# Score products of a recurrent head cut to the keys and queries that each level uses

## The diff under test

For a level of s tokens, the first 64 - s keys of a chunk become the stationary columns and the last 64 - s queries the moving ones; the result goes into the first 64 - s partitions of that chunk's half of the bank and into the last 64 - s positions. What is no longer written is zeroed once in the set-up, in the two banks concerned.

```diff
             dve.wait_ge(sh["kept"], 48)
             dve.memset(qk[:], 0.0)
+            for t in SCORE[0:2]:
+                dve.memset(t[:], 0.0)
...
                         for m in range(NL):
                             for half in range(2):
                                 at = slice((2 * n + half) * CHUNK, (2 * n + half + 1) * CHUNK)
-                                out = SCORE[n % 2][half * CHUNK:(half + 1) * CHUNK, 0:NL * CHUNK].rearrange("p (t l) -> p t l", l=NL)
-                                a, b = (kq[:, m, at], kq[:, m, at]) if m < NL - 1 else (key[:, at], hq[:, h % 2, at])
-                                last = pe.matmul(out[:, :, m], a, b, start=True, stop=True)
+                                s = LEVELS[m] if m < NL - 1 else 0
+                                keys, queries = slice(at.start, at.stop - s), slice(at.start + s, at.stop)
+                                out = SCORE[n % 2][half * CHUNK:(half + 1) * CHUNK - s, 0:NL * CHUNK].rearrange("p (t l) -> p t l", l=NL)
+                                a, b = (kq[:, m, keys], kq[:, m, queries]) if m < NL - 1 else (key[:, keys], hq[:, h % 2, queries])
+                                last = pe.matmul(out[:, s:, m], a, b, start=True, stop=True)
                         last.then_inc(h_sc.sem, 1)
```

## What the kernel has to compute

```python
b = jnp.cumsum(lfc, axis=2)
o_inter = jnp.einsum('bhik,bhkv->bhiv', qc * jnp.exp(b), state)
diff = b[:, :, :, None, :] - b[:, :, None, :, :]
decay = jnp.exp(jnp.where(causal, diff, -jnp.inf))
scores = jnp.einsum('bhik,bhjk,bhijk->bhij', qc, kc, decay)
o_intra = jnp.einsum('bhij,bhjv->bhiv', scores, vc)
```

## Baseline

| | before |
|---|---|
| median time | 2658.15 us |
| time of the profiled execution | 2651.37 us |
| its span | 2649.6 us |
| TensorE busy with matmuls | 2512.9 us (95%) |
| VectorE busy | 1732.5 us (65%) |
| ScalarE busy | 1138.2 us (43%) |
| GpSimd busy | 892.6 us (34%) |
| chain that ended last: TensorE, VectorE, ScalarE | 75%, 11%, 6% |
| of it, score products (line 1656) | 2% |
| first 915 us: TensorE busy, granted clock | 817.36 us, 0.97 |

### One profiled run, no edit

The page is one execution under the profiler, slowest core; times in us unless marked ns, Lnnn a source line. Parts: engine busy times, 40 slices in busy tenths (PEclk is TensorE's granted clock), DMA queues, the critical chain, the costliest instruction groups (busy, mean ns, idle before and its releaser), DMA issues.

```text
span 2649.6 us, 40212 instructions
## 1 busy us (share of the span) xinstructions
PE 2512.9 (95%) x14110; PEld 2028.1 (77%) x14110; DVE 1732.5 (65%) x3014; ACT 1138.2 (43%) x2164; POOL 892.6 (34%) x1018
## 2 busy tenths in 40 slices
PE   7898989899899899989998999999999999999999
PEld 5676767677667677868777888878888888888887
DVE  6678667657766747566656776787666354556665
ACT  5465455555555535644655322342223323323331
POOL 1333100000000055347424766747665222222222
PEclk9999999999999899999999999999999999999999
DMA  4432433343353343164224334323244953444664
GB/s 184 150 115 88 174 118 113 118 163 107 102 186 120 115 166 109 53 241 170 72 94 157 108 131 167 128 96 126 97 137 167 304 167 104 143 133 147 209 187 143
DMA packets 186562, 371.67 MB, mean 140 GB/s; under 512 B 13936, under 2 KB 79984, under 8 KB 183664
## 3 DMA queue, kind: packets, MB, share of 16 engines
q1 hardware_dynamic: 181200, 359.51, 40.6%
q10 hardware_dynamic: 5152, 9.51, 1.0%
HBM read 286.71 MB, written 79.89 MB: 138 GB/s over the span
## 4 chain that ended last, share of the span: by engine, by line
PE 75%; DVE 11%; ACT 6%; issue 5%; DMA 2%; POOL 1%; ACTq 0%; SPq 0%; DVEq 0%; POOLq 0%
PE bank L3264 8%; PE bank L3266 8%; PE bank L3268 8%; PE bank L3244 6%; PE bank L3241 6%; PE bank L3240 6%; PE bank L1573 5%; PE bank L1576 4%; PE bank L1583 4%; PE bank L2189 3%; PE bank L2190 3%; PE bank L2194 3%; PE bank L1656 2%; PE bank L2241 1%; PE bank L2220 1%
## 5 line engine op out<-in xcount | busy, mean ns | idle before, releaser
L478 POOL TENSOR_TENSOR wlo<-raw,whi 128x256 fp32r<-128x256 f32 x372 | 321.3, 895 | 1082.7 <-ACT whi L1180 610.5
L1573 PE MATMUL bank<-hi,whi 128*128 128x512 f32 x704 | 298.8, 424 | 2.7 <-ACT whi L1176 1.3
L1576 PE MATMUL bank<-lo,whi 128*128 128x512 f32 x704 | 283.7, 403 | 0.0
L3264 PE MATMUL bank<-hi,whi 128*128 128x512 f32 x896 | 275.9, 389 | 0.0
L3268 PE MATMUL bank<-hi,wlo 128*128 128x512 f32 x896 | 275.9, 389 | 0.0
L3266 PE MATMUL bank<-lo,whi 128*128 128x512 f32 x896 | 275.9, 389 | 0.0
L3056 DVE TENSOR_TENSOR lo<-h,hi 128x1024 fp32r<-128x1024 f32 x80 | 125.1, 1563 | 172.8 <-ACT hi L2820 172.8
L2751 POOL TENSOR_TENSOR wlo<-h,whi 128x256 fp32r<-128x256 f32 x160 | 126.3, 814 | 300.7 <-ACT whi L2812 300.7
L2189 PE MATMUL bank<-hi,whi 128*128 128x512 f32 x504 | 208.6, 414 | 11.1 <-DVE h L2082 6.4
L2190 PE MATMUL bank<-lo,whi 128*128 128x512 f32 x504 | 197.9, 393 | 0.0
L3264 PEld LDWEIGHTS bank<-hi,whi 128*128 128x128 f32 x896 | 168.2, 188 | 34.9
(11 more groups left out here) (387 smaller groups left out, 5600.3 us busy)
## 6 DMA issues: line engine op xcount, KB each, us to landing
h<-hidden_scratch SPq DMA_DIRECT2D x96, 512.0 KB, 4.1
raw<-w_mix SPq DMA_DIRECT2D x88, 512.0 KB, 4.0
raw<-w_cross SPq DMA_DIRECT2D x64, 512.0 KB, 3.5
raw<-w_mlp SPq DMA_DIRECT2D x64, 512.0 KB, 4.7
wlo<-mixer_lows_scratch SPq DMA_DIRECT2D x60, 512.0 KB, 3.7
hidden_scratch<-hT SPq DMA_DIRECT2D x116, 256.0 KB, 2.1
h<-w_mlp SPq DMA_DIRECT2D x112, 256.0 KB, 2.9
mixer_lows_scratch<-wlo SPq DMA_DIRECT2D x22, 512.0 KB, 2.9
```

Source lines behind the costliest of these rows:

```text
L478: last = pool.tensor_tensor(wlo[:, i, cols], raw[:, i, cols], whi[:, i, cols].bitcast(F32), ALU.subtract)
L1573: pe.matmul(out, w, hi[:, k, :], start=k == 0, stop=False)
L1576: pe.matmul(out, w, lo[:, k, :], start=False, stop=False)
L3264: pe.matmul(down_bank(i)[:], wh[:, cols], xh[:, i % 2, :], start=K == 0, stop=False)
```

## Measured

New time over old: 1.0025, so close to no change.

The kernel became slower: 2664.78 us in the median of 18 runs, against 2658.0 us for 18 runs of the kernel before taken beside it. The ratio is 1.0025, 95% interval [1.0017, 1.0033], so about 6.6 us.

What follows compares the result with a forecast made beforehand. TensorE, working in order, was taken as mostly on the chain in the first 915 us. Saving 7.4 us in 64 score groups, 70% arriving (about 5 us), less clears under 1 us, gave 2653 us, range 2645 to 2664 us.

Steps and rivals of the forecast that it cites:

- if a record's cost follows its columns: Score groups: cutting 63 of 384 columns saves 0.115 us of 0.70 us a group, 7.4 us over 64 groups.
- a fixed cost of a record: Score products on TensorE: if the 29 ns a record are fixed whatever its columns, nothing changes; no separate chance given.
- the 0.115 us of the sum: Predicted saving per score group on TensorE: 63/384 of the 0.70 us that the 24 records of six levels take.
- the losing side: The slower outcome, chance 0.22: tile-shape changes around the 32-column level or odd widths eat the gain, ending near 2664 us.
- two changes of 0.1 us in each of 64 groups: Score groups: the 32-column level makes two stationary-tile shape changes, 13 us in all; slower outcome's chance 0.22.
- odd widths that keep the two halves of a chunk pair from overlapping: Score products: alternative way to the slower side, kernel ending near 2664 us; slower outcome's chance 0.22.
- 13 us lost less 7 us gained: Score groups: 13 us from shape changes or lost overlap against the 7.4 us column saving, ending near 2664 us.
- The clears: Two small clears added in the set-up, the only other thing to grow, put at under 1 us.
- The share that reaches the end: Part of the 7.4 us TensorE saving that shortens the kernel: 70%, about 5 us; the rest runs into VectorE waits.

## Looking back

### Why the prediction was wrong

The forecast was 2653 us, within 2645 to 2664 us, and faster by over 0.2% as the likeliest outcome. The kernel took 2664.78 us and was 0.25% slower.

**Main cause: the 32-key level makes TensorE change between two kinds of stationary tile, twice in each of 64 score groups.** From a group's first record to its last it took 0.813 us before and 0.970 us after. With one key more at that level (33 stationary columns in place of 32, everything else as in the change) it took 0.725 us and the loss was gone: 0.9993 of the time before, interval [0.9979, 1.0007]. With the other five levels left whole and only this one cut to 32 keys, a group took 1.030 us and the kernel lost 0.29% [0.16, 0.42]. With a second level at 32 columns a group went to 1.191 us and the kernel to 0.45% [0.29, 0.60] over. With the 32-key level made first, in 47 of the 64 groups straight after a product of 128 columns, the same products took 0.835 us. The loss goes with the changes, not with the columns streamed.

**The step that failed** was "if a record's cost follows its columns", applied to all six levels. It holds roughly down to 33 columns: four records of 33 keys and 32 queries took 0.06 us where four of 64 by 64 took 0.12 us, which also rules out a fixed cost of a record, the forecast's other case. Even there a group gained 0.088 us and not the 0.115 us of the sum; the missing 0.027 us lies inside the unchanged last product, whose second pair of records starts 0.079 us after its first pair where 0.052 us is steady. (Records come in pairs 0.007 us apart; a step is counted from the last record of one pair to the first of the next, as a median over the groups.) At 32 the step breaks: four records took 0.18 us, and the unchanged product behind them 0.17 us in place of 0.12 us. Start by start against the kernel with 33 keys, the first record of 32 columns comes 0.100 us later (0.138 us after the one ahead of it, in place of 0.038 us) and the first record behind the level again 0.100 us (0.126 in place of 0.026 us). The second pair inside the level comes 0.024 us later, and the second pair of the last product 0.021 us. Together that is 0.245 us, four fifths of it at the two edges. Whether the 0.024 us belong to the change or to records of 32 columns is open, as no kernel had several such levels in a row. So in place of a gain of 0.115 us, a group gained 0.088 us and lost 0.245 us: 0.157 us more.

**The mechanism had been named, on the losing side.** The prediction read from the trace that starts are 0.32 and 0.33 us apart where 0.23 us is steady, when 128-column and 64-column tiles follow each other, and it said that two changes of 0.1 us in each of 64 groups, or odd widths that keep the two halves of a chunk pair from overlapping, would end near 2664 us. The changes happened, the odd widths cost nothing, and a slower kernel had been given a chance of 0.22. That 2664 us met the measured time is in part luck. It came from 13 us lost less 7 us gained, all of it arriving; over all groups the traces show 16.2 us lost (62.4 less the 46.2 us with 33 keys) and 6.1 us gained, and of the net 10.2 us about 6.6 us arrived. The trace already showed such a delay at the edges of score groups; what it could not show was that 48 columns count as the 64 kind and 32 do not. The Trainium skill, "TensorEngine Tiling (Array Packing)", sections "Key Properties" and "When to Use Tiling", says that a change of tiling mode drains TensorE, and that 64 and 32 stationary columns call for different column tilings. The runs agree: between 64 and 33 columns no such delay is seen, and going to 32 and back costs 0.245 us a group, about 0.12 us a change. No run here shows a drain apart from the delay.

**The clears** were counted as under 1 us. They take 1.03 us of VectorE together. The kernel with 33 keys has them too and is not measurably slower than before, so they are not the cause; their own effect was not separated.

**The share that reaches the end** was put at 70%. Against the kernel before, the sum of all group times, first start to last, moved by -6.1, +10.2, +13.6 and +23.8 us with 33 keys, with the change, with level 32 alone and with two such levels. The ratios make that about -1.9, +6.6, +7.7 and +12 us in the kernel (each ratio less one, times the time before; their intervals reach 3.7, 2.1, 3.5 and 4.1 us either way). So in the middle of these intervals half to two thirds of the extra time arrived at the end in those three slower kernels. The fourth does not fit that: with the 32-key level first, the groups and the ways into them take 3.4 us more, and the kernel took 4.8 us more, from 1.9 to 7.7 us. So a fixed share is not shown. Of the 6.1 us that the 33-key kernel saves, 1.9 us arrived in the middle of its interval, which holds none as well.

Waits of TensorE do not explain the missing share of the change. Before (waiter, releaser, us in total, times, longest):

```profile
PE bank L1670 <- DVE st L1440: 17.9, 4, 4.8
PE bank L1670 <- DVE hs L1450: 13.9, 10, 2.8
PE bank L1549 <- ACT sqsum L1238: 12.9, 4, 3.3
PE bank L1709 <- issue: 8.7, 5, 2.7
PE bank L1639 <- ACT ktok L1232: 4.0, 5, 1.1
PE bank L2189 <- ACT whi L1986: 3.9, 3, 2.5
```

and after:

```profile
PE bank L1674 <- DVE st L1442: 16.7, 4, 4.6
PE bank L1674 <- DVE hs L1452: 12.8, 10, 2.7
PE bank L1551 <- ACT sqsum L1238: 11.8, 4, 3.0
PE bank L1713 <- issue: 11.7, 5, 3.8
PE bank L1641 <- ACT ktok L1232: 2.2, 5, 0.5
PE bank L2193 <- ACT whi L1990: 6.0, 3, 4.0
```

Four of these fall, by 1.2, 1.1, 1.1 and 1.8 us: a TensorE that arrives later waits 5.2 us less there for VectorE and ScalarE. But two rise by 3.0 us (the sliding-window score products) and 2.1 us, and all rows of that view together give 132 us before and 132 us after. With two levels at 32 columns they give 127.5 us, so there a part may have gone into the waits. With 33 keys they give 138 us: the sliding-window score products waited 14.0 us in place of 8.7 us, which would account for most of what the 33-key kernel saved and did not bring to the end. These are single profiles.

The granted clock also moved. Averaged over the span and then over the runs it was 0.9823 of full speed in the 23 runs of the kernel before, 0.9827 with 33 keys, 0.9835 with the 32-key level first, 0.9853 with level 32 alone and 0.9842 with two such levels. Times the span, the rise of 0.003 with level 32 alone comes to some 8 us and that of 0.002 with two levels to some 5 us, an estimate of what the higher clock is worth there; why it rose no run shows. For the change no clocks of the runs before beside it are on record. So where the rest of its 10.2 us went stays open.

### What to carry to other kernels

Before narrowing the stationary side of a product, look whether the new width still belongs to the same kind of tile as its neighbours: here 33 columns gained and 32 lost, in the same place. Where one narrow product stands among wider ones, one column more, or an order with fewer changes, saved TensorE more (0.970 us a group became 0.725 and 0.835 us) than the cut saves where it adds no change (0.088 us a group). The kernel as a whole was not measurably faster than before with 33 keys, and still 0.18% slower with the other order. Widths below 32 were not run. And a delay that the trace already shows at a change of shape should be priced for every new change that an edit may make; where the trace can't show whether a width counts as a change, as here with 32, the sum should be given both ways.

### What the runs showed that was not expected

Records of different stationary widths, from 64 down to 33 columns, follow each other at a pace that shrinks with the width, but for the 0.027 us on the way back from 33 to 64; only 32 stands apart. The first start after a change is late by much the same whichever pair it is: 0.32 us in place of 0.23 us from 128 to 64 columns and equally from 128 to 32, 0.152 us in place of 0.052 us from 64 to 32. Behind a change to 64 columns the next pair is late too, by some 0.05 us (0.100 us after the first in place of 0.052 us). So the level made first, out of a 128-column product, rides on a change that is paid anyway, and the group pays only the way back.
